# Moving the loading, rounding and splitting of the merge stage's first four weights

## What was changed

The loads of the first four merge units (`merge_first(0)`) are issued ahead of the bias loads of heads 4 to 7. Their rounding and splitting moves from the last four steps to steps `merge_at(l)`: 6, 12, 18, 24 of 32 items in the first layer, and 3, 6, 9, 12 of 16 in the second. TensorE's program is the same.

```diff
+        def merge_at(l):
+            step = len(n_items[l]) // (RING + 1)
+            return [step * (j + 1) for j in range(RING)]
...
+                u = AT["merge", l]
+                def merge_first(mm):
+                    c, v = mm * P, u + 5 * mm
+                    unit(v, rows(win, c + C_GT, P))
+                    unit(v + 1, rows(io["ret_w_out"][l], c, P))
+                    unit(v + 2, rows(win, c + (C_GT + D), P))
+                    unit(v + 3, rows(io["na_fou_w_out"][l], c, P))
+                merge_first(0)
                 for h in range(4, NH):
                     sp.wait_ge(n_max, n0[l] + len(n_items[l]) // 4 * (h // 2 - 2) + 3 + h % 2)
                     load_bias(sp, l, h)
-                u = AT["merge", l]
                 for mm in range(KD):
...
-                    unit(v, rows(win, c + C_GT, P))
-                    unit(v + 1, rows(io["ret_w_out"][l], c, P))
-                    unit(v + 2, rows(win, c + (C_GT + D), P))
-                    unit(v + 3, rows(io["na_fou_w_out"][l], c, P))
+                    if mm:
+                        merge_first(mm)
...
-                    if 0 <= t - (len(items) - RING) < RING:
-                        rounded(AT["merge", l] + t - (len(items) - RING))
+                    if t in merge_at(l):
+                        rounded(AT["merge", l] + merge_at(l).index(t))
...
-                    if 0 <= t - (len(items) - RING) < RING:
-                        split(AT["merge", l] + t - (len(items) - RING))
+                    if t in merge_at(l):
+                        split(AT["merge", l] + merge_at(l).index(t))
```

More of the change, by code:

```diff
@@ L532, in mixer @@
                     ada_load(i, n)
-                for h in range(4, NH):
-                    sp.wait_ge(n_max, n0[l] + len(n_items[l]) // 4 * (h // 2 - 2) + 3 + h % 2)
-                    load_bias(sp, l, h)
                 u = AT["merge", l]
-                for mm in range(KD):
-                    c = mm * P
-                    v = u + 5 * mm
+                def merge_first(mm):
+                    c, v = mm * P, u + 5 * mm
                     unit(v, rows(win, c + C_GT, P))
@@ L545, in mixer @@
                     unit(v + 3, rows(io["na_fou_w_out"][l], c, P))
+                merge_first(0)
+                for h in range(4, NH):
+                    sp.wait_ge(n_max, n0[l] + len(n_items[l]) // 4 * (h // 2 - 2) + 3 + h % 2)
+                    load_bias(sp, l, h)
+                for mm in range(KD):
+                    c = mm * P
+                    v = u + 5 * mm
+                    if mm:
+                        merge_first(mm)
                     for n in range(MERGE_LOADS[l][mm]):
```

## What the kernel has to compute

```python
s_loc = einsum('bhqd,bhiqjd->bhqij', qr, kn) * scale + bias      # 8 heads of 64, bias from a table
s_ctx = einsum('bhqd,bhmd->bhqm', qr, kc) * scale
p = softmax(concatenate([s_loc, s_ctx]))
...
y_x = (sigmoid(g_ret) * y_ret + sigmoid(g_na) * y_na + sigmoid(g_fou) * y_fou) @ w_o
```

## Where the time went without the edit

| what | before |
|---|---|
| time, median of 3 | 2410.9 us |
| profiled execution, its own time | 2411.63 us |
| its span | 2409.7 us |
| TensorE busy | 2361.1 us, 98% |
| VectorE busy | 1604.8 us, 67% |
| ScalarE busy | 932.4 us, 39% |
| chain that ended last, TensorE's share | 87% |
| second layer, 2005.4 to 2043 us (attention without splits) | TensorE busy 35.97 of 37.6 us, clock 1.00 |
| second layer, 2043 to 2062 us (the four splits) | TensorE busy 15.00 of 19 us, clock 1.00 |
| first layer, 724 to 762 us (attention without splits) | TensorE busy 37.91 of 38 us, clock 1.00 |
| first layer, 762 to 781 us (the four splits) | TensorE busy 16.17 of 19 us, clock 0.91 |

### Its profile

The page is one execution under the profiler, slowest core; times in us unless marked ns, Lnnn a source line. Parts: engine busy times, 40 slices in busy tenths (PEclk is TensorE's granted clock), DMA queues, the critical chain, the costliest instruction groups (busy, mean ns, idle before and its releaser), DMA issues.

```text
span 2409.7 us, 33082 instructions
## 1 busy us (share of the span) xinstructions
PE 2361.1 (98%) x13276; PEld 2039.6 (85%) x13276; DVE 1604.8 (67%) x2128; ACT 932.4 (39%) x1381; POOL 125.9 (5%) x158
## 2 busy tenths in 40 slices
PE   7999999999999999999999999999999999999998
PEld 4888988998877888898889888889889896998996
DVE  7567658856368545686666786676688556778656
ACT  3422346442126322352224464224555324444343
POOL 1000001101100000010000010000011020000000
PEclk9999999999999999999999999999999999999999
DMA  8555555651233444544456575446556344676763
GB/s 294 175 164 173 191 193 163 182 182 62 55 111 85 125 132 130 159 136 153 159 173 201 175 219 166 158 157 202 191 175 178 113 118 119 210 249 188 235 203 122
DMA packets 466445, 396.33 MB, mean 164 GB/s; under 512 B 34149, under 2 KB 418293, under 8 KB 466037
## 3 DMA queue, kind: packets, MB, share of 16 engines
q1 hardware_dynamic: 450704, 386.98, 51.1%
q10 hardware_dynamic: 15588, 7.23, 1.1%
HBM read 392.99 MB, written 1.17 MB: 164 GB/s over the span
## 4 chain that ended last, share of the span: by engine, by line
PE 87%; DVE 8%; ACT 2%; issue 2%; DMA 1%; ACTq 0%; POOL 0%; SPq 0%; DVEq 0%
PE ps L1612 26%; PE ps L1614 26%; PE ps L1613 26%; DVE wl L997 2%; PE ps L1900 1%; PE ps L1976 1%; PE ps L1955 1%; PE ps L2069 1%; DVE st L1065 1%; DMA araw<-in_ada_w 1%; PE ps L1675 1%; ACT wh L576 1%; ACT tB L596 1%; PE ps L1710 1%; PE ps L1881 1%
## 5 line engine op out<-in xcount | busy, mean ns | idle before, releaser
L997 DVE TENSOR_TENSOR wl<-raw,wh 128x1024 fp32r<-128x1024 f32 x560 | 681.4, 1221 | 585.0 <-ACT wh L576 583.7
L576 ACT ACTIVATE wh<-raw 128x1024 fp32r<-128x1024 f32 x560 | 591.9, 1059 | 1201.8 <-PE ps L1614 1120.8
L1612 PE MATMUL ps<-hh,wh 128*128 128x256 f32 (+1 forms) x2720 | 888.5, 327 | 5.4 <-DVE hl L1170 3.9
L1613 PE MATMUL ps<-hl,wh 128*128 128x256 f32 (+1 forms) x2720 | 880.5, 324 | 0.0
L1614 PE MATMUL ps<-hh,wl 128*128 128x256 f32 (+1 forms) x2720 | 880.5, 324 | 0.0
L1612 PEld LDWEIGHTS ps<-hh,wh 128*128 128x128 f32 x2720 | 517.9, 190 | 50.7 <-DVE hl L1170 5.0
L1613 PEld LDWEIGHTS ps<-hl,wh 128*128 128x128 f32 x2720 | 518.0, 190 | 41.7 <-issue 1.0
L1614 PEld LDWEIGHTS ps<-hh,wl 128*128 128x128 f32 x2720 | 517.7, 190 | 40.7
L1012 DVE SCALAR_TENSOR_TENSOR acc<-araw,c,acc 128x1024 f32<-128x1024 f32 x210 | 258.6, 1279 | 56.6 <-DMA araw<-in_ada_w 55.1
L1612 PE MATMUL ps<-wh,stage_h_f 128*128 128x512 f32 x616 | 240.8, 391 | 2.0 <-DVE stage_l_f L1254 2.0
L1613 PE MATMUL ps<-wl,stage_h_f 128*128 128x512 f32 x616 | 239.8, 389 | 0.0
(11 more groups left out here) (195 smaller groups left out, 2295.0 us busy)
## 6 DMA issues: line engine op xcount, KB each, us to landing
raw<-in_ffa_w SPq DMA_DIRECT2D x204, 512.0 KB, 4.3
raw<-in_ffb_w SPq DMA_DIRECT2D x168, 512.0 KB, 3.8
raw<-in_mix_w_in SPq DMA_DIRECT2D x148, 512.0 KB, 4.3
araw<-in_ada_w SPq DMA_DIRECT2D x136, 512.0 KB, 5.2
raw<-in_ret_w_out SPq DMA_DIRECT2D x16, 512.0 KB, 4.5
raw<-in_na_fou_w_out SPq DMA_DIRECT2D x16, 512.0 KB, 4.0
raw<-in_mix_w_o SPq DMA_DIRECT2D x16, 512.0 KB, 3.5
raw<-in_ada_w SPq DMA_DIRECT2D x8, 512.0 KB, 5.2
```

Source lines behind the costliest of these rows:

```text
L576: A.activation(w_home(u)[0], raw[:, s, :], ACT.Copy).then_inc(w_rounded, 1)
L997: V.tensor_tensor(low, raw[:, s, :], f(high), ALU.subtract).then_inc(w_split, 1)
L1612: T.matmul(out, a[0], b[0], start=start, stop=False)
L1613: T.matmul(out, a[0], b[1], start=False, stop=False)
```

## Timing with the edit

Change in run time: +0.24%.

| | before | changed |
|---|---|---|
| median | 2410.90 us (9 runs, 2410.11 to 2411.96) | 2417.37 us (9 runs, 2415.90 to 2418.42) |
| ratio to before | | 1.0024, 95% interval 1.0015 to 1.0032 |
| span of the profiled execution | 2409.7 us | 2416.5 us |

The changed kernel is slower, by 6.5 us by the medians. It lies above the forecast range of 2406.5 to 2415.5 us.

What follows compares the result with a forecast made beforehand. The prediction took TensorE's sequence (98% busy) to bound the kernel. From 2410.9 us it added 2 for the second layer's attention and took off 1 for the first's, rounded to 2412.0 us, range 2406.5 to 2415.5.

Steps and rivals of the forecast that it cites:

- the price of a split: On VectorE's chain in the attention: each split costs 2.4 us wherever it stands, 1.22 for itself and 1.20 waiting for ScalarE's rounding.
- The second layer: Second attention: splits in steps 3, 6 and 9 delay VectorE; its end was expected 2 us later, 0 to 3.
- The step that failed: First attention: four splits cost 9.6 us, perhaps 2 absorbed; its end was expected 1 us earlier, between 3 earlier and 2 later.
- the remainder is what the tail loses now: First attention: of 9.6 us for four splits, what is left after perhaps 2 absorbed equals the present loss in the last steps.
- The argument of the cover: Second attention: VectorE did its last splits for nothing during TensorE's first merge product, 2.95 us; begun some 4 us later, it covers little.
- The low clock under the first layer's product: First layer's first merge product: the low clock there, worth about 1.5 us, may go.
- the early loads bring nothing: Loads of the first merge weights: issuing them earlier saves nothing, as no split in the last steps waits for a transfer.
- The strongest way to the other side: Both attentions: VectorE's two-item lead hides most of each lone split; 6 of 6.8 us idle and slow clock go: 2405 us.

## Afterwards

### Why the prediction was wrong

The changed kernel took 2417.37 us against 2410.90, ratio 1.0024 (1.0015 to 1.0032). The forecast was 2412.0 us with a range of 2406.5 to 2415.5, most likely within 0.2%.

The attention goes through items, one in each step: TensorE makes an item's scores, VectorE takes their maximum and normalises the item before, and TensorE transposes and multiplies a few steps later. The first merge product, with the first of the four weights, stands among TensorE's last steps and needs nothing of the attention, but TensorE works in program order.

The main cause: VectorE's split of a weight, with its wait for ScalarE's rounding, costs VectorE's chain 2.4 us in any step. TensorE's first merge product stands behind the transposes of item 13 in the second layer (29 in the first), so it can start only when that item is normalised. In the kernel before, two of the four splits come ahead of that point and the other two run, for the most part, while TensorE makes the product; spread evenly, all four come ahead and the product covers none. Two more splits are 4.9 us by this price, and the product began 4.44 us later in the first layer and 5.36 in the second. (In the second, VectorE also lost 0.6 us more to normalisations beside GpSimd's masking. In the first, item 29 was normalised 0.7 us before TensorE came to its transposes: what held TensorE up there were its earlier waits behind the spread splits, the last long one 1.27 us behind the split of step 24.) Of that delay 1.38 and 1.76 us came back behind the product's start (9.37 us became 7.99, 9.12 became 7.36): in the first layer it is the slow clock of the kernel before, in the second mostly the waits that the product had left uncovered. That leaves 3.06 and 3.60, together 6.66 us.

It is shown three ways. With the product moved behind the attention, so that it covers no split in either order, the kernel before rises by 9.55 us to 2419.85, a part of it by a slower clock, and the changed order stands at 2418.07. With two splits early and two back under the product, the time is 2410.0 against 2410.92 of before. And with the splits spread but each one step behind its rounding, which takes the 1.2 us wait out of each, it is 2408.65 against 2410.3.

Point by point:

- That the price of a split does not depend on where it stands was right. From one item's maximum to the next it is 4.27 us with a split and 1.84 or 1.85 without, in both kernels.
- The second layer was judged rightly in kind and too small in size. The forecast had the product start "some 4 us later" and the attention end 2 us later; it was 5.36 and 3.60, and the 1.6 us are the rest of the miss. How far VectorE falls behind was close: 7.8 us later at step 12 (forecast about 7), 2.9 at item 15 (forecast about 2).
- The step that failed is the first layer. Four splits were put at 9.6 us; 2 of it would be absorbed by the slack of the short items (half of this layer's items have 256 keys instead of 512), and "the remainder is what the tail loses now", the tail being the last four steps, where the kernel before has its splits. So this layer would end 1 us earlier. The absorbed part was nearly right: at step 28 VectorE was 8.4 us later than before, so 1.3 of 9.7 us were absorbed. But the tail of the kernel before had not lost the remainder of 7.6 us ahead of the product. From step 28 to the normalisation of item 29 the lag fell from 8.4 to 4.0 us, by 4.4, which is two splits; the other two lay behind the product's start, and the product lasts 5.6 us here at the full clock. The argument of the cover was made for the second layer and left out for the first. It measured +3.06 us instead of -1, and this is 4 of the 5.4 us by which the forecast was off.
- The low clock under the first layer's product was right: 1.5 us was given for it and 1.38 us came back. Windows of the kernel before over the last splits of the first layer (stretch, length, busy time of PE, PEld, DVE, ACT, POOL, clock, DMA share, GB/s):

```profile
771.00:774.00 3.00, 1.42 (x10) 1.17 (x10) 1.85 (x4) 1.97 (x4) 0.00 (x0) 1.00 0.58 175
774.00:777.00 3.00, 2.39 (x9) 1.83 (x8) 1.81 (x6) 1.77 (x4) 0.00 (x0) 0.63 0.58 167
777.00:780.00 3.00, 3.00 (x12) 2.47 (x11) 1.81 (x6) 2.37 (x5) 0.00 (x0) 0.81 0.54 162
780.00:783.00 3.00, 3.00 (x19) 2.61 (x19) 2.58 (x4) 1.21 (x1) 0.00 (x0) 1.00 0.44 123
```

  TensorE was busy for 1.42 of 3 us; in the next 3 us the mean granted clock is 0.63, between its two levels (1.2 GHz is 0.5, 2.4 GHz is 1.00). The product's first matmuls start 0.43 us apart, the later ones 0.23. Timeline of TensorE in the kernel before:

```profile
776.55 0.63 PE L1612 MATMUL ps<-hh,wh 128*128 128x512 f32 x1
776.98 0.63 PE L1613 MATMUL ps<-hl,wh 128*128 128x512 f32 x1
...
778.68 0.39 PE L1612 MATMUL ps<-hh,wh 128*128 128x512 f32 x1
778.91 0.39 PE L1613 MATMUL ps<-hl,wh 128*128 128x512 f32 x1
```

  The Trainium skill, "TensorE: Matmul & The Clock Gate", Part 1, states for a moving size of 512 a start-to-start of 426.7 ns at 1.2 GHz and 215.7 at 2.4; the trace agrees with the first and is somewhat slower than the second.
- That the early loads bring nothing was right: alone they gave 2409.7 us against 2410.3.
- The strongest way to the other side, that a lead of two items hides most of a split that stands alone, did not happen: VectorE gains only 0.35 us a step on TensorE (1.84 against 2.19 us) and each split took 2.4 of its lead. With the wait taken out a split costs 1.15 us (2.99 less 1.84 from maximum to maximum), and then the spread order is level with the kernel before.

### What to carry to other kernels

Before spreading side work over a loop, ask what long independent operation of the bottleneck engine covers it where it stands, and count how many pieces stand ahead of that operation's start before and after. Spread pieces are taken in only by the slack of the steps, here 0.35 us a step in the second layer against 2.4 us a piece. And put a consumer of another engine's result a step behind the producer: here the wait between rounding and split was half of the price (4.27 us a step became 2.99, against 1.84 without a split), and taking it out returned 8 us.

### What the runs showed of the hardware

TensorE's clock fell without a long pause. In the last steps of the first attention of the kernel before its waits were 0.76, 1.12 and 0.61 us, with work between them, and the clock then went to 0.63; the changed kernel has waits of the same size (1.27 us the longest there, 2.50 of 4 us busy) and holds 1.00. So does the kernel before in its second attention, with waits of 0.98 and 1.48 us just ahead of the product. What makes the difference is open. With the product moved behind the attention in the kernel before, the windows of that stretch show 0.52 and 0.50:

```profile
768.00:774.00 6.00, 3.35 (x22) 2.36 (x20) 4.74 (x11) 2.73 (x6) 0.00 (x0) 1.00 0.30 87
774.00:778.00 4.00, 2.40 (x8) 1.51 (x8) 2.27 (x6) 2.44 (x7) 0.00 (x0) 0.52 0.52 155
778.00:782.00 4.00, 3.10 (x12) 2.29 (x12) 3.02 (x4) 3.25 (x5) 0.00 (x0) 0.50 0.53 152
```

A normalisation on VectorE that takes 0.49 us took 1.56 in the changed kernel where GpSimd was masking a bias table and both started together, and 1.27 in the run with each split one step behind its rounding, where the masking had started 0.29 us before. VectorE and GpSimd in the changed kernel:

```profile
2032.34 1.56 DVE L1446 TENSOR_SCALAR prob<-prob,nms 128x512 f32<-128x512 f32 x1
```

```profile
2032.35 1.27 POOL L982 TENSOR_TENSOR bias<-bias,wmask 128x512 f32<-128x512 f32 x1 [1.96 <-DMA bias<-rpb_table]
```

The Trainium skill, "Advanced Engine Details and Errata", VectorE Performance Modes, says that VectorE's second SBUF port is shared with GpSimd, and that GpSimd's instructions and those of VectorE that use both ports block each other. The slow rows agree with it; the trace does not show which ports an instruction uses, and no run here took the masking away.
